# First x in two loads, an early table load, a later row matmul and a held third x

## What was changed

The first x is loaded in two parts of four channel groups, not in four of two, with two semaphores. ScalarE runs a tanh on one column ahead of its list, so that its table load stands there. In the second start list of TensorE, `rb+1` moves from ahead of the first gate pair to behind the second. The third x (`x == 2`) waits for the fifth weight slice besides what it waited for. GpSimd's first diagonal build (`dg0`) waits until the second unit's scaling has released the row bank.

```diff
 PE_FIRST = (
     "ss0@4 ss1 ss2 ss3",
-    "rb@3 ss0@4 ss1 ss2 ss3 k@0 v@1 rb+1@6 gl0@2 gv0@5 gl1@7 gv1@0 gl2@1 gv2@2 gl3@5 gv3@3",
+    "rb@3 ss0@4 ss1 ss2 ss3 k@0 v@1 gl0@2 gv0@5 gl1@7 gv1@0 rb+1@6 gl2@1 gv2@2 gl3@5 gv3@3",
...
-        s_w, s_x0 = [sem("w%d" % i) for i in range(14)], [sem("x0_%d" % i) for i in range(4)]
+        s_w, s_x0 = [sem("w%d" % i) for i in range(14)], [sem("x0_%d" % i) for i in range(2)]
...
-        s_identb, s_half, s_df = sem("identb"), sem("half"), sem("df")
+        s_identb, s_half, s_df, s_table = sem("identb"), sem("half"), sem("df"), sem("table")
...
                     if x == 0:
-                        for p in range(4):
-                            h.dma_start(out=XT[:, 2 * p:2 * p + 2, :].rearrange("p k c -> p (k c)"),
-                                        in_=xT_d[0, :, 1024 * p:1024 * p + 1024]).then_inc(s_x0[p], 16)
+                        for p in range(2):
+                            h.dma_start(out=XT[:, 4 * p:4 * p + 4, :].rearrange("p k c -> p (k c)"),
+                                        in_=xT_d[0, :, 2048 * p:2048 * p + 2048]).then_inc(s_x0[p], 16)
                     else:
                         if x >= 2:
 
                             released(h, ("rb", 0 if x == 2 else x - 1, ()))
+                        if x == 2:
+                            h.wait_ge(s_w[4], 16)
...
                 a.dma_start(out=dst, in_=src).then_inc(s_const[n], 16)
+            a.wait_ge(s_memset, 1)
+            a.activation(out=SS[:, 0:1], in_=nhalf[:], func=AF.Tanh).then_inc(s_table, 1)
...
-                    if x == 0:
-                        a.wait_ge(s_x0[p], 16)
-                    elif p == 0:
+                    if x == 0 and p % 2 == 0:
+                        a.wait_ge(s_x0[p // 2], 16)
+                    elif x and p == 0:
...
                     if x == 0:
-                        for p in range(4):
+                        for p in range(2):
                             g.wait_ge(s_x0[p], 16)
...
                         g.wait_ge(s_const["id32"], 16)
                         g.wait_ge(s_const["dww"], 16)
+                        released(g, ("rb", 1, ()))
```

## What the kernel has to compute

```python
def hybrid_layer(x, norm_g, w_in, sink, dw_w, dw_b, ln_g, ln_b, w_out):
    h = rms_norm(x, norm_g)
    proj = h @ w_in
    q, k, v, g_attn, u_conv, g_conv = jnp.split(proj, SPLITS, axis=-1)
    ...
    attn = windowed_gqa(q, k, v, sink)        # |t-s| <= 128, ALiBi, learned sink
    conv = conformer_conv(u_conv, dw_w, dw_b, ln_g, ln_b)  # GLU, width 31, LayerNorm, SiLU
    mix = jnp.concatenate([attn * jax.nn.silu(g_attn),
                           conv * jax.nn.silu(g_conv)], axis=-1)
    return x + mix @ w_out
...
    return rms_norm(x, final_g)
```

## Baseline

| what | before |
|---|---|
| median of 3 runs | 1218.67 us |
| profiled execution, its own time | 1218.73 us |
| its span, slowest core (core 3) | 1217.0 us |
| spans of the 8 cores | 1211.0 to 1217.0 us |
| granted TensorE clock, mean of each core | 0.988 to 0.991 |
| TensorE busy | 1144.4 us (94%) |
| VectorE busy | 851.1 us (70%) |
| ScalarE busy | 699.5 us (57%) |
| GpSimd busy | 287.7 us (24%) |
| longest waits of TensorE in the first 110 us, on ScalarE's squares | 15.1 us in 7 waits |
| the same, on the root rows (VectorE) | 10.2 us in 2 waits |
| the same, on weight slices (DMA) | 3.9 us in 2 waits |

### Profiler output for the unedited kernel

How to read it: one execution, slowest core, us unless ns; L and a number is a source line. 1 busy time by engine, 2 the same in 40 slices (tenths; PEclk the granted TensorE clock), 3 DMA queues, 4 the chain that set the end, 5 groups by cost and what they waited for, 6 DMA issues and landing times.

```text
span 1217.0 us, 28721 instructions; the slowest of 8 cores (1211.0 to 1217.0 us)
## 1 busy us (share of the span) xinstructions
PE 1144.4 (94%) x9548; PEld 553.7 (45%) x9548; DVE 851.1 (70%) x1610; ACT 699.5 (57%) x1029; POOL 287.7 (24%) x410
## 2 busy tenths in 40 slices
PE   3799999999999999999999999999999999999875
PEld 1444444444444444454444444444444444444332
DVE  4535767769576776968677695867769586777686
ACT  3436565666556466656556575565656556564662
POOL 4001131312222131222213122221312222131233
PEclk9999999999999999999999999999999999999997
DMA  9981435333453533345353434535343453514404
GB/s 215 201 148 71 109 105 143 106 121 93 139 143 102 147 105 115 98 140 143 105 143 105 133 81 144 137 106 143 105 130 84 139 143 105 144 36 141 141 2 173
DMA packets 61487, 148.60 MB, mean 122 GB/s; under 512 B 7456, under 2 KB 40480, under 8 KB 59168
## 3 DMA queue, kind: packets, MB, share of 16 engines
q1 hardware_dynamic: 58752, 138.75, 38.9%
q0 software_dynamic: 2016, 7.87, 4.0%
q10 hardware_dynamic: 576, 0.15, 0.1%
HBM read 85.66 MB, written 33.55 MB: 98 GB/s over the span
## 4 chain that ended last, share of the span: by engine, by line
PE 82%; DVE 6%; issue 5%; DMA 3%; POOL 2%; ACT 1%; DVEq 0%; POOLq 0%; SPq 0%; ACTq 0%
PE ps L442 18%; PE ps L576 18%; PE ps L431 16%; PE ps L543 10%; PE ps L493 5%; PE ps L512 5%; PE ps L523 3%; DMA sb_Wp<-w_in 2%; PE ps L484 2%; DVE sb_T L935 2%; PE ps L532 1%; POOL sb_MA L1024 1%; DVE sb_T L947 1%; PE ps L555 1%; PE ps L449 1%
## 5 line engine op out<-in xcount | busy, mean ns | idle before, releaser
L431 PE MATMUL ps<-sb_XN,sb_Wp 128*128 128x512 bf16 x1152 | 267.9, 379 | 1.4 <-DVE sb_T L941 1.3
L680 ACT ACTIVATE sb_PT<-ps 128x1024 bf16<-128x1024 f32 x188 | 191.0, 1019 | 101.5 <-PE ps L512 100.2
L442 PE MATMUL ps<-sb_XN,sb_Wp 128*128 128x512 bf16 (+1 forms) x1024 | 235.6, 374 | 0.0
L847 DVE TENSOR_TENSOR sb_PT<-sb_PT,sb_ET 128x1024 bf16<-128x1024 bf16 x192 | 143.4, 765 | 70.7 <-ACT sb_PT L680 70.7
L1024 POOL TENSOR_TENSOR sb_MA<-sb_TO,sb_SGA 128x256 bf16<-128x256 f32 x128 | 97.7, 764 | 361.0 <-DVE sb_TO L861 354.7
L431 PEld LDWEIGHTS ps<-sb_XN,sb_Wp 128*128 128x128 bf16 x1152 | 107.0, 98 | 130.1 <-issue 13.7
L442 PEld LDWEIGHTS ps<-sb_XN,sb_Wp 128*128 128x128 bf16 x1024 | 92.4, 98 | 103.0 <-issue 10.4
L955 DVE TENSOR_TENSOR sb_XTOK<-ps,sb_XTOK 128x1024 f32<-128x1024 f32 x60 | 73.4, 1223 | 92.5 <-PE ps L576 92.3
L576 PE MATMUL ps<-sb_Wo,sb_MTA 128*128 128x512 bf16 x512 | 132.7, 382 | 1.2 <-DVE sb_XT L955 0.9
L576 PE MATMUL ps<-sb_Wo,sb_MTC 128*128 128x512 bf16 x512 | 132.3, 381 | 0.0
L493 PE MATMUL ps<-sb_Wp,sb_XN 128*128 128x512 bf16 x512 | 121.7, 382 | 5.5 <-ACT sb_QT L652 5.5
(11 more groups left out here) (99 smaller groups left out, 1479.0 us busy)
## 6 DMA issues: line engine op xcount, KB each, us to landing
sb_R<-sb_HB SPq DMA_DIRECT2D x256, 135.0 KB, 3.2
sb_XT<-xT SPq DMA_DIRECT2D x15, 2048.0 KB, 9.9
sb_XTOK<-xtok SPq DMA_DIRECT2D x60, 512.0 KB, 3.8
y<-sb_XTOK SPq DMA_DIRECT2D x60, 512.0 KB, 2.7
sb_Wp<-w_in POOLq DMA_DIRECT2D x9, 512.0 KB, 30.1
sb_XT<-xT SPq DMA_DIRECT2D x4, 512.0 KB, 8.5
sb_R<-xT SPq DMA_DIRECT2D x1, 2048.0 KB, 15.9
sb_Wo<-w_out POOLq DMA_DIRECT2D x4, 512.0 KB, 25.6
```

What stands on the lines that cost most here:

```text
L431: m = t.matmul(P, lhsT=weight(kc, c0, 128), rhs=xn_of(stage[1], kc, x0, 512), start=(kc == 0), stop=(kc == KC - 1))
L442: m = t.matmul(out, lhsT=weight(kc, c0, 128), rhs=x, start=(kc == 0), stop=(kc == KC - 1))
L680: a.activation(out=PT[:, i % 2, kb, :, :], in_=PSA[:, b:b + 2, :], func=AF.Exp, scale=0.125, bias=kbias[:, kcol:kcol + 1] if edge else 0.0 ...
L847: v.tensor_tensor(out=PT[:, i % 2, kb, :, :], in0=PT[:, i % 2, kb, :, :], in1=ET[:, kb, :, :], op=ALU.mult).then_inc(s_pt, 1)
```

## Measured

New time over old: 1.0066, so slower.

The changed kernel is slower: the median of 4 runs is 1226.59 us (1224.98 to 1227.85), beside 1218.63 us for the kernel before (4 runs, 1217.55 to 1219.7). The ratio is 1.0066, 95% interval 1.0053 to 1.0079, so 0.5% to 0.8%, and the median lies above the forecast range, which ended at 1225.0. Executions in which the cores of one die ran longer at a lower clock are left out of every median in this document.

What follows compares the result with a forecast made beforehand. DMA engines bound the start until 46.84 us, then TensorE computes without a break. The 6 us gained on weights are given back by the later third x: +0.6 to +2.3, about +1.6, so 1220.3 us, range 1217.3 to 1225.0.

Steps and rivals of the forecast that it cites:

- The fifth slice lands at about 40.3 us, not 46.6: At the start: without the third x sharing the DMA engines (6.4 us), the fifth weight slice lands near 40.3, not 46.6.
- The third x needs 13.3 us from its issue: Third x's load, issued at about 40.5: 2.3 us of start and 11.0 of transfer, landing between 52 and 54.
- The other way that the forecast allowed: Third x, its queue now empty, lands by 49; the fourth gate pair starts at 61; time 1216.0 us.
- Behind the landing stand 11.8 us of ScalarE's list and its sums: After the third x lands: squares, evictions, exponentials, tanh and matmuls take 11.8 us before the fourth gate pair.
- The fourth gate pair starts at 64.2 to 65.8, before at 63.55: Second unit's fourth gate pair, behind the third x, starts at 64.2 to 65.8; before, at 63.55.
- TensorE reaches the first sums at about 55 us: TensorE at the start reaches the first sums early, at about 55, and idles some 4 us ahead of the third.
- The two-part first x and the table load are worth little: At the start, ahead of the weight wait: both shift under 1 us, so they are worth little.
- VectorE is no longer held by the diagonal build: At the start: with GpSimd's diagonal build later, VectorE should not be held there; no size given.
- From there on nothing changes: After the second unit's fourth gate pair and TensorE's waits, the rest of the kernel runs as before.

## Review

### Why the prediction was wrong

The main cause of the slower kernel is the third x's new wait for the fifth weight slice (the hold). Put alone into the kernel before, it gave 1226.9 us, ratio 1.0062 (1.0045 to 1.0079); taken out of the changed kernel it left 1220.6 us, ratio 1.0015 (0.9997 to 1.0033); the whole change had 1.0066 (1.0053 to 1.0079). The forecast named this mechanism and mis-sized it: +1.6 us was expected, +8.0 measured in the medians (1218.63 to 1226.59; in the mean of the profiled cores +5.5). The step that failed is the time that the held x needs from its issue to its landing: 13.3 us in the forecast, 17.5 in the mean of the cores and 18.7 on core 3, whose rows the forecast used. A second step failed beside it: the fifth weight slice came at least as early as forecast, but TensorE gained nothing by it. Point by point:

- *The fifth slice lands at about 40.3 us, not 46.6.* It came earlier still: 38.1 us on core 3, where the third x, which waits for it, was issued at 38.2 (37.9 in the mean of the cores). Right in kind; that the issue was some 2 us earlier than the forecast's 40.5 hid as much of the miss in the next step.
- *The third x needs 13.3 us from its issue.* This is the term that failed. It was the sum of 2.3 us of start and 11.0 of transfer, the latter from x's share of the DMA engines' time (58%) in the 11 us in which most of it was moved. Both parts were short. The first packet went out 4.1 us after the issue, in the kernel before as in the changed one, and from the first packet to the end of the last it took 13.5 us before and 12.6 changed (means of 8 cores). The kernel before could have shown it: the same sum for the load in its old place gives 13.3 us too, and the load measured 19.6 on core 3 and 18.3 in the mean. The new place had its own part: x took turns with larger weight packets (7.0 KB on average, 3.6 before) and had 49% of the engines' time. With the wait taken out of the changed kernel, x was issued at 32.5 us, met packets of about 4 KB and took 15.4. The other way that the forecast allowed, a landing by 49 us, was far off: the earliest of the eight cores had 53.5.
- *Behind the landing stand 11.8 us of ScalarE's list and its sums.* Right: 11.3 on core 0 (56.02 to 67.30), 11.4 on core 3 (57.06 to 68.44). (The parts named in the forecast add up to 11.7, and 52 plus 11.8 is 63.8, not the 64.2 of its lower bound.) With the factors' exponentials moved ahead of those squares the kernel fell to 1221.1 us, ratio 1.0017 (1.0007 to 1.0027), with the hold still in.
- *The fourth gate pair starts at 64.2 to 65.8, before at 63.55.* It started at 68.44 on core 3, 4.9 us later and not 0.6 to 2.3. The sum closes with the measured load: issued at 38.2, 18.7 to the landing, 0.1 to the squares and 11.4 behind them make 68.4. The mean of the eight cores moved as much, from 62.1 to 66.9.
- *TensorE reaches the first sums at about 55 us.* It reached them at 60.1 on core 3, where they stood at 59.3 before, and at 61.4 on core 0. The late constants (first row matmul 26.08 instead of 20.65), a wait of 4.01 us for VectorE's gate product on each of the eight cores, and 16 gate matmuls at the lower clock behind it (4.00 us instead of 2.12, granted clock 0.50) had used up the early weights: the second unit's K started at 49.2 us in the mean of the cores, 47.4 before. In VectorE's list the gate product stands behind the second unit's scaling, and that began only after the row matmul, which the change had moved to a later place. With the hold alone in the kernel before, TensorE was 2.0 us early at the second unit's K and then waited for squares twice.
- *The two-part first x and the table load are worth little.* Missed in kind, small in size: the two-part load made VectorE read the norm constants at 19.6 us instead of 11.8 in the mean. Without the hold, four loads in place of two gave ratio 1.0013 (1.0001 to 1.0025), and two loads with the constants issued first 0.9997 (0.9986 to 1.0009), against 1.0015 (0.9997 to 1.0033) with two loads and the constants third in their queue. By the mean span of the eight cores the late constants cost 2.9 us (1214.0 to 1216.9). With the hold they add nothing that shows: the hold alone, with early constants, was as slow as the whole change.
- *VectorE is no longer held by the diagonal build.* Right, and worth nothing: the instruction that took 3.34 us took 0.23. Before, TensorE waited 4.79 us for the root behind it, but then waited for weights anyway; in the changed kernel it came to that row matmul after the root was there.
- *From there on nothing changes.* Right for the mean of the cores (span less the start of window 0's first scores 1127.5 and 1127.8 us). Two things were left out, though. TensorE's clock fell behind the waits: on cores 3, 5 and 7 of the changed kernel the fourth gate pair took 4.80 to 5.28 us and not 3.63, on the other five 3.63; with the hold alone seven of eight cores had 5.00 to 6.32. And the slowest core fell back further than the mean: it ended 4.8 us behind it in the four runs, 2.6 in those of the kernel before. With some 5.5 us in the mean of the cores, that is nearly the whole of the 8.0 us. In the profile this was core 0, which lost some 4 us more behind the first scores, at a granted clock of 0.83 twice inside window 0; before, it had 1.00 there. Whether the hold causes such dips stays open: with the hold alone the slowest core ended 3.3 us behind the mean.

### What to carry to other kernels

A load that is held back so that others pass is not faster for it: here its issue moved by 11.4 us and its landing by 10.7. Before trusting a sum for its new duration, put the same sum to a load that the trace already timed from issue to landing: here it gave 13.3 us for one that had taken 19.6. Then correct for what will be in the queues at the new time and for their packet sizes, and take the start-up from a load issued while other queues are full. Then look at what stands behind it in each engine's fixed list; work that does not need the load belongs ahead of it. And a small load that everything waits for should be the first in its queue, since with large packets in the other queues its place counts more than its size.

### What the runs showed of the hardware

A small load landed later when the packets of another queue were larger and it was not first in its own. The 7 KB of norm constants landed 9.5 us after their issue with the first x in four loads, 17.8 with it in two, and 8.1 with the constants first in their queue. In the mean of the cores it was 9.7, 17.6 and 7.3. x's queue sent 1124 packets with 4.42 MB in the first 20 us of the kernel before (core 3) and 662 with 4.27 MB in the changed kernel (core 0), so its packets were larger, 6.5 KB instead of 3.9 on average. That the turns with them are what delays the constants is argued from these counts; that the place in the queue matters was tested.

TensorE fell to the lower of its two clock levels (1.2 and 2.4 GHz) after some short waits and not after others. Core 5 of the changed kernel:

```profile
67.62 0.29 PE L471 MATMUL ps<-sb_XSQ,sb_onesb 128*32 128x128 bf16 x8 [2.42 <-ACT sb_XSQ L639]
68.56 0.30 PE L471 MATMUL ps<-sb_XSQ,sb_onesb 128*32 128x128 bf16 x8 [0.65 <-ACT sb_XSQ L639]
68.79 5.28 PE L444 MATMUL ps<-sb_XN,sb_Wp 128*128 128x512 bf16 x16
```

Two waits of 2.42 and 0.65 us stand ahead of 16 matmuls that took 1.65 us more than the 3.63 on core 0, where the waits were 0.75 and 0.65; the granted clock from 68 to 74 us is 0.72. But with the hold alone, core 1 had waits of 2.33 and 0.65 us at the same place and still took 3.63, so these lengths do not settle it. And the clock of core 0 in window 0 (columns: stretch, us, TensorE busy, granted clock, DMA share, GB/s), before and then changed:

```profile
120.00:130.00 10.00, 10.00 (x97) 1.00 0.44 102
```

```profile
120.00:130.00 10.00, 10.00 (x61) 0.83 0.01 2
```

The Trainium skill, in "TensorE: Matmul & The Clock Gate" (Part 1: The HAM clock gate (the "warmup" mystery)), gives two levels, 1.2 GHz when idle and 2.4 GHz when busy. The granted clock of 0.50 on core 0 of the changed kernel from 46 to 50 us, where 16 gate matmuls took 4.00 us instead of 2.12, agrees.

A VectorE instruction was held for as long as GpSimd ran its diagonal build. In the kernel before, timeline:

```profile
22.68 7.56 POOL L994 TENSOR_TENSOR sb_DG<-sb_MTC 128x1024 bf16<-128x1024 f32 x4
...
27.00 3.34 DVE L903 TENSOR_SCALAR sb_NP<-sb_PV 128x128 int32<-128x128 int32 x1
```

It ended at 30.34, the build at 30.24. On all eight cores it took 2.9 to 4.6 us. With the build moved the same instruction took 0.23 us. The scaling instructions beside the same build (L802) ran undisturbed, 0.67 us each. The Trainium skill, in "SBUF — State Buffer" (SBUF: two separate sides), describes a port pair that the two engines share as an exclusive lock, held for a whole instruction; the trace agrees for L903.
